# mLSTM gate rows and key transposes inside the projection, input kept on chip, output norm by diagonal matrices; DeltaNet output in two stages

**Trace summary.** The page is one execution under the profiler, slowest core; times in us unless marked ns, Lnnn a source line. Parts: engine busy times, 40 slices in busy tenths (PEclk is TensorE's granted clock), DMA queues, the critical chain, the costliest instruction groups (busy, mean ns, idle before and its releaser), DMA issues.

```text
span 2774.5 us, 34450 instructions
## 1 busy us (share of the span) xinstructions
PE 2436.4 (88%) x13160; PEld 2089.5 (75%) x13160; DVE 1421.4 (51%) x1603; ACT 1127.6 (41%) x1350; POOL 362.4 (13%) x191
## 2 busy tenths in 40 slices
PE   5899599674899999995799659999998999899997
PEld 4667598664899999995587458888886887688885
DVE  2346467434699999996312552262212444343333
ACT  2344554321677777774223232212223651222221
POOL 0100101001455555552000000000000000000000
PEclk9899799886999999998899789999998989899998
DMA  5201000120699999998132003223232001223220
GB/s 199 91 18 44 1 1 1 61 65 0 239 373 382 378 378 378 377 383 308 42 106 91 16 0 107 91 92 106 91 106 76 1 1 63 75 92 101 96 91 38
DMA packets 145018, 357.97 MB, mean 129 GB/s; under 512 B 6576, under 2 KB 82480, under 8 KB 128400
## 3 DMA queue, kind: packets, MB, share of 16 engines
q1 hardware_dynamic: 142736, 346.64, 35.0%
q0 software_dynamic: 2176, 9.83, 0.9%
HBM read 336.52 MB, written 19.92 MB: 128 GB/s over the span
## 4 chain that ended last, share of the span: by engine, by line
PE 77%; DVE 9%; issue 5%; ACT 4%; DMA 3%; DVEq 1%; ACTq 1%; POOLq 0%; POOL 0%; SPq 0%; PEldq 0%
PE PS L332 22%; PE PS L1710 10%; PE PS L349 9%; PE PS L2429 6%; PE PS L2444 6%; PE PS L1696 5%; PE PS L1090 4%; PE PS L2290 2%; PE PS L403 2%; DMA raw<-in_w_down 2%; PE PS L2273 1%; PE PS L2300 1%; DVE wlo L256 1%; PE PS L1554 1%; DVEq L2523 1%
## 5 line engine op out<-in xcount | busy, mean ns | idle before, releaser
L256 DVE TENSOR_TENSOR wlo<-raw,whi 128x2048 fp32r<-128x2048 f32 x246 | 597.4, 2429 | 648.4 <-ACT whi L249 647.8
L249 ACT ACTIVATE whi<-raw 128x2048 fp32r<-128x2048 f32 x246 | 470.5, 1913 | 535.4 <-PE PS L332 180.0
L332 PE MATMUL PS<-act_hi,whi 128*128 128x512 f32 x704 | 274.1, 389 | 3.5 <-DVEq L2523 2.7
L332 PE MATMUL PS<-act_hi,wlo 128*128 128x512 f32 x704 | 273.9, 389 | 0.0
L332 PE MATMUL PS<-act_lo,whi 128*128 128x512 f32 x704 | 273.9, 389 | 0.0
L1674 POOL TENSOR_TENSOR st_lo<-sorted_h,st_hi 128x512 fp32r<-128x512 f32 x64 | 192.8, 3013 | 11.6 <-POOL st_hi L1671 11.6
L349 PE MATMUL PS<-whi,act_hi 128*128 128x512 f32 x448 | 176.1, 393 | 16.0 <-DVEq L2523 16.0
L349 PE MATMUL PS<-wlo,act_hi 128*128 128x512 f32 x448 | 175.3, 391 | 0.0
L349 PE MATMUL PS<-whi,act_lo 128*128 128x512 f32 x448 | 175.3, 391 | 0.0
L256 DVE TENSOR_TENSOR wlo_x<-raw,whi_x 128x2048 fp32r<-128x2048 f32 x64 | 145.8, 2278 | 37.6 <-ACT whi_x L249 37.3
L1710 PE MATMUL PS<-whi,st_hi 128*128 128x256 f32 x520 | 153.1, 294 | 6.9 <-POOL st_lo L1674 6.9
(11 more groups left out here) (523 smaller groups left out, 5249.3 us busy)
## 6 DMA issues: line engine op xcount, KB each, us to landing
raw<-in_w_up SPq DMA_DIRECT2D x80, 1024.0 KB, 6.0
raw<-in_w_down SPq DMA_DIRECT2D x80, 1024.0 KB, 6.4
raw<-in_w_in SPq DMA_DIRECT2D x66, 1024.0 KB, 5.2
raw<-in_w_gate SPq DMA_DIRECT2D x64, 1024.0 KB, 6.7
y_sorted<-y_sb SPq DMA_DIRECT2D x64, 256.0 KB, 5.9
raw<-in_w_out SPq DMA_DIRECT2D x8, 1024.0 KB, 5.1
raw<-in_w_ml SPq DMA_DIRECT2D x4, 1024.0 KB, 4.9
raw<-in_w_sc SPq DMA_DIRECT2D x4, 1024.0 KB, 4.9
```

The costliest lines, as they stand in the source:

```text
L249: nc.scalar.activation(parts(u, wide)[0], raw[:, raw_slot(u), :], ACT.Copy).then_inc(hi_ready, 1)
L256: nc.vector.tensor_tensor(lo, raw[:, raw_slot(u), :], hi.bitcast(F32), ALU.subtract).then_inc(lo_ready, 1)
L332: last = nc.tensor.matmul(ps[:, m, :], a, b, start=(c == 0 and k == 0), stop=(c == KT - 1 and k == 2))
```

**Old kernel.**

| | before |
|---|---|
| median of 3 runs | 2780.7 us |
| the profiled execution: its own time, its span | 2776.36 us, 2774.5 us |
| mean granted TensorE clock | 0.938 |
| TensorE matmul busy | 2436.4 us (88%) |
| VectorE busy | 1421.4 us (51%) |
| ScalarE busy | 1127.6 us (41%) |
| chain that ended last: PE, DVE, ACT, DMA | 77%, 9%, 4%, 3% |

**Reference program.**

```
# layer 1, DeltaNet output (4 heads of 128), joined with the attention's output
o = rms_norm(o, out_norm_g) * silu(zf)
x = x + concatenate([attn, dn], -1) @ w_out            # then a 64-expert MoE

# layer 2
h = rmsnorm(x, norm_mix_g); proj = h @ w_in
b = cumsum(log_sigmoid(f_pre)); dmat = b[t] - b[s] + i_pre[s]    # causal, per head
s = (q . k) * exp(dmat - m_t)
num = s @ v + a_inter * (C q);  den = sum(s) + a_inter * (n . q)
h_tilde = num / max(|den|, exp(-m_t))                  # 4 heads of 256
C, n = decay * C + (w_state * k)^T v, ...
y_ml = head_rmsnorm(sigmoid(ml_o) * h_tilde, ml_norm_g)
merged = sigmoid(g_ml)*(y_ml @ w_ml) + sigmoid(g_sc)*(y_sc @ w_sc) + sigmoid(g_sb)*(y_sb @ w_sb)
x = x + merged @ w_out
x = x + square(relu(rmsnorm(x) @ w_up)) @ w_down;  return rmsnorm(x)
```

**Patch.** DeltaNet output: SiLU is applied to `z` where the projection is evicted, and four stages (norm, gate, transposes, split) become two. `dense` gets a hook for TensorE (`pe_also`), run ahead of each unit. In the mLSTM projection the gate rows (`ml_rows`) and the key transposes (`ml_keys`) become side work of its 16 units, in PSUM banks 4 to 7; the broadcast of `rR` over the partitions, by four matmuls and four ScalarE copies before, goes through DRAM. The mLSTM's work tiles move out of `act_hi` and `act_lo`, so `x` isn't normalised and transposed a second time; two raw weight buffers hold some of them instead, and `branches` loads its units 2 and 3 only when the pairs are done. The squares of `y` are summed by ScalarE inside the pairs, and the output norm becomes a matmul of each tile of `y` with a diagonal matrix of its scales in place of a transpose.

```
 dense(..., pe_also=None)
         def pe_part(pe):
             for j in range(n):
+                if pe_also:
+                    pe_also(pe, j)
                 pe.wait_ge(lo_ready, u0 + j + 1)
 # DeltaNet projection
-        return nc.scalar.activation(z_tok[:, ms, :], ps, ACT.Copy)
+        return nc.scalar.activation(z_tok[:, ms, :], ps, ACT.Silu)
 # DeltaNet output
-    normalise("ndo", ...)
-    gate_z()
-    transposes("tdn", ..., n_c=4, dst_f32=mix_d)
-    split_into("smix", mix, act_hi, act_lo)
+    def gated_norm():
+        def act_part(act, st):
+            for i in range(4):
+                nc.scalar.activation(sq[quarter i], o[quarter i], ACT.Square).then_inc(s_sq, 1)
+            nc.scalar.activation(mix_hi[:, 0:2, :], mix[:, 0:2, :], ACT.Copy).then_inc(s_hi, 1)
+            act.wait_ge(s_var, 1)
+            nc.scalar.activation(inv, ss, ACT.Sqrt).then_inc(s_std, 1)
+            nc.scalar.activation(mix_hi[:, 2:4, :], mix[:, 2:4, :], ACT.Copy).then_inc(s_hi, 1)
+        def dve_part(dve, st):
+            for i in range(4):
+                st(V.tensor_tensor(dn_z[:, i, :], dn_o[:, i, :], z_tok[:, i, :], ALU.mult))
+                dve.wait_ge(s_sq, i + 1)
+                st(V.tensor_reduce(ss[quarter i], sq[quarter i], X_AXIS, ALU.add))
+            st.wait()
+            V.tensor_scalar(ss, ss, 1.0 / DD, EPS, ALU.mult, ALU.add).then_inc(s_var, 1)
+            dve.wait_ge(s_hi, 1)
+            V.tensor_tensor(mix_lo[:, 0:2, :], mix[:, 0:2, :], mix_hi[:, 0:2, :].bitcast(F32), ALU.subtract)
+            dve.wait_ge(s_std, 1)
+            st.then(V.reciprocal(inv, inv))
+            V.tensor_tensor(n, z, inv (broadcast), ALU.mult)
+    gated_norm()
+    with together():
+        add_stage(dve=mix_rest)          # mix_lo[:, 2:4, :]
+        transposes("tdn", ..., n_c=4, dst_hi=mix_hi[:, 4:8, :], dst_lo=mix_lo[:, 4:8, :])
-    dense("wout", ..., "dve", lent=(SPLIT, delta_stage))
+    dense("wout", ..., "dve", mix_hi, mix_lo, lent=(SPLIT, delta_stage))
 # mLSTM projection
-    dense("ml", ..., "act", loaded=RAW)
-    ml_rows()
-    ml_keys()
+    def ml_projection():
+        def pool_part(pool, st):
+            nc.gpsimd.memset(v_aug[:, :, :, DM:VA], 1.0)
+            pool.wait_ge(s_r, 1)
+            pool.dma_start(R_rows, rR[0:HM, :]).then_inc(s_rows[0], 16)
+            pool.wait_ge(s_rows[0], 16)
+            pool.dma_start(Rb[:, :, :], R_rows (broadcast to 128 partitions)).then_inc(s_rows[1], 16)
+        def dve_also(dve, st, j, left):
+            # j 0, 1: gates and log; 2: scans, to rR and rm; 4: ucol, emcol; 5: rlast, wst
...
+        def act_also(act, st, j, left):
+            # j 0: Exp, Ln; 6: Exp of wst and emcol
...
+            elif j >= KEYS:                    # 8 to 15
+                act.wait_ge(s_w, 1)
+                act.wait_ge(s_kt, j - KEYS + 1)
+                for b in range(2):
+                    last = nc.scalar.activation(kw[...], PS[:, bank, ...], ACT.Copy, scale=wst[...])
+                last.then_inc(s_kc, 1)
+        def pe_also(pe, j):
+            # j 3: 8 transposes of gt and lf; 5: 8 of ri and rm
...
+            elif j >= KEYS:
+                if j >= KEYS + 3:
+                    pe.wait_ge(s_kc, j - KEYS - 2)
+                elif j == KEYS:
+                    pe.wait_ge(evac["act"], key_units)
+                for b in range(2):
+                    for k in range(2):
+                        last = nc.tensor.transpose(PS[:, bank, ...], mk[...], ident)
+                last.then_inc(s_kt, 1)
+        dense("ml", ..., "act", loaded=RAW, act_also=..., dve_also=..., pool_part=..., pe_also=...)
+    ml_projection()
-    y_tok, cst, sT, abc in act_hi and act_lo
+    lent = [o_raw + (Stream.n + i) % RAW * UNIT * 4 for i in (2, 3)]
+    y_h = at("y_h", o_b + 16 * KB, [P, HM, TT, DM])
+    cst, abc in lent[0], sT in lent[1]
 # in ml_pair, ScalarE
+            for c in range(TT):
+                for hb, h in enumerate(heads):
+                    act.wait_ge(s_y, 2 * c + hb + 1)
+                    nc.scalar.activation(so[:, c, ...], y_h[:, h, c, :], ACT.Square, accum_out=stat_y[...])
 # mLSTM output norm
-    with together():
-        normalise("ny", yh, ...)
-        normalise("h2bn", x[:, :, :], xn3[:, :, :], ...)
-    transposes("ty", ..., dst_hi=y_hi, dst_lo=y_lo)
-    transposes("h2bt", ...)
+    def normalise_and_turn():
+        # ScalarE: Sqrt; then per c: y_hi[:, c] = Copy(PS[:, c], scale=gain)
+        def dve_part(dve, st):
+            V.tensor_scalar(ss, ss, 1.0 / DM, EPS, ALU.mult, ALU.add).then_inc(s_var, 1)
+            dve.wait_ge(s_std, 1)
+            st.then(V.reciprocal(inv, inv))
+            for i in range(HM * TT):
+                V.tensor_scalar(turn_by[:, i, :], ident, inv[:, i:i + 1], None, ALU.mult).then_inc(s_dg, 1)
+            for c in range(KT):
+                dve.wait_ge(s_h, c + 1)
+                V.scalar_tensor_tensor(ym_lo[:, c, :], PS[:, c, :], col("ml", c), y_hi[:, c, :] ..., ALU.mult, ALU.subtract)
+        def pe_part(pe):
+            for c in range(KT):
+                h, k = divmod(c, 2)
+                pe.wait_ge(s_dg, TT * (h + 1))
+                for tt in range(TT):
+                    last = nc.tensor.matmul(PS[:, c, tt tile], y_h[:, h, tt, k half], turn_by[:, h * TT + tt, :], start=True, stop=True)
+                last.then_inc(s_t, 1)
+    normalise_and_turn()
 # branches
-        part(w_ml, ..., merge_with(sig_w, True), y_hi, y_lo)
+        part(w_ml, ..., merge_with(sig_w, True), y_hi, ym_lo)
-    dense("branches", ..., pool_part=lambda pool, st: nc.gpsimd.memset(sc_z[:, :, 0:2], 0.0)...)
+    dense("branches", ..., pool_part=pads, lent=(SPLIT, mlstm_stage))   # pads: the same, after w_ml's units
```

More of the change, by code:

```diff
@@ L277, in together, with dense @@
                        for e in ("sp", "pe", "act", "dve", "pool") if any(e in m for m in members)})
-    def dense(tag, sources, mode, out_fn, by, acc_hi=act_hi, acc_lo=act_lo, loaded=0, lent=None, act_also=None, dve_also=None, pool_part=None):
+    def dense(tag, sources, mode, out_fn, by, acc_hi=act_hi, acc_lo=act_lo, loaded=0, lent=None, act_also=None, dve_also=None, pool_part=None, pe_also=None):
         u0, n = Stream.n, len(sources)
@@ L1329, in build @@
     dn_n = at("dn_n", o_b + 16 * KB, [P, TT, 512])
-    normalise("ndo", heads128(dn_o), heads128(dn_n), stat_d[:, 0, :], stat_d[:, 1, :], DD, dn_sq[:, :])
-    def gate_z():
-        s_z = local("gz")
-        def act_part(act, st):
-            nc.scalar.activation(dn_z[:, :, :], z_tok[:, :, :], ACT.Silu).then_inc(s_z, 1)
-        def dve_part(dve, st):
-            dve.wait_ge(s_z, 1)
-            nc.vector.tensor_tensor(dn_n[:, :, :], dn_n[:, :, :], dn_z[:, :, :], ALU.mult)
-        add_stage(act=act_part, dve=dve_part)
@@ L1359, in build @@
-    split_into("smix", mix, act_hi, act_lo)
+    mix_hi = at("mix_hi", o_a + 16 * KB, [P, KT, T], F32R)
+    mix_lo = at("mix_lo", o_w + 8 * KB, [P, KT, T], F32R)
+    def gated_norm():
+        s_sq, s_var, s_std, s_hi = local("gn_sq"), local("gn_var"), local("gn_std"), local("gn_hi")
+        o, z, n, sq = heads128(dn_o), heads128(dn_z), heads128(dn_n), dn_sq[:, :].rearrange("p (g w) -> p g w", w=DD)
+        ss, inv = stat_d[:, 0, :], stat_d[:, 1, :]
+        G = TT * HD // 4
+        def act_part(act, st):
+            for i in range(4):
+                nc.scalar.activation(sq[:, i * G:(i + 1) * G, :], o[:, i * G:(i + 1) * G, :], ACT.Square).then_inc(s_sq, 1)
+            nc.scalar.activation(mix_hi[:, 0:2, :], mix[:, 0:2, :], ACT.Copy).then_inc(s_hi, 1)
+            act.wait_ge(s_var, 1)
+            nc.scalar.activation(inv, ss, ACT.Sqrt).then_inc(s_std, 1)
+            nc.scalar.activation(mix_hi[:, 2:4, :], mix[:, 2:4, :], ACT.Copy).then_inc(s_hi, 1)
+        def dve_part(dve, st):
+            V = nc.vector
+            for i in range(4):
+                st(V.tensor_tensor(dn_z[:, i, :], dn_o[:, i, :], z_tok[:, i, :], ALU.mult))
+                dve.wait_ge(s_sq, i + 1)
+                st(V.tensor_reduce(ss[:, i * G:(i + 1) * G], sq[:, i * G:(i + 1) * G, :], X_AXIS, ALU.add))
+            st.wait()
[4 more added lines that the diff above has]
+            st.then(V.reciprocal(inv, inv))
+            V.tensor_tensor(n, z, inv.rearrange("p (g w) -> p g w", w=1).broadcast_to([P, TT * HD, DD]), ALU.mult)
+        add_stage(act=act_part, dve=dve_part)
@@ L1361, in residual_out, with mix_rest @@
+    gated_norm()
+    def mix_rest(dve, st):
+        nc.vector.tensor_tensor(mix_lo[:, 2:4, :], mix[:, 2:4, :], mix_hi[:, 2:4, :].bitcast(F32), ALU.subtract)
+    with together():
+        add_stage(dve=mix_rest)
+        transposes("tdn", lambda tt, c: dn_n[:, tt, c * P:(c + 1) * P], lambda c: col("dn_out"), n_c=4, dst_hi=mix_hi[:, 4:8, :], dst_lo=mix_lo[:, 4:8, :])
     def residual_out(eng, st, j, ps, ms):
@@ L1363, in residual_out @@
         return nc.vector.tensor_tensor(x[:, ms, s], x[:, ms, s], ps, ALU.add)
```

(144 more changed lines are left out.)

**Outcome.** New time over old: 0.9823, so faster.

The changed kernel takes 2730.97 us (median of 4 runs, 2728.78 to 2734.31) where the kernel before took 2780.47 (median of 4, 2776.38 to 2784.22). The ratio is 0.9823, with a 95% interval of 0.9806 to 0.9841: 49.5 us less. The profiled execution took 2729.66 us with a span of 2727.9, 46.6 less than the span of 2774.5 before.

A forecast was written before the change was run, and what follows sets the result against it. The prediction took the kernel, where changed, to be bound by chains between large products while TensorE mostly waits. Savings of 8.5 us (DeltaNet output), 19 (gate rows, keys) and 18.5 (output norm) sum to 46: 2735 us, between 2724 and 2749.

The forecast's parts named there:

- The DeltaNet's output: Last state's first square to first matmul with w_out: 22.7 us become 14, so 8.5 us go.
- Gate rows and keys: After the mLSTM projection's last split: 30.3 us become side work, 11 us of TensorE work are added, 19 us go.
- the price of a key transpose: In the mLSTM projection: 32 key and 8 gate transposes at between 0.23 us and 345 ns each.
- neither ScalarE nor VectorE would hold the units back: In the mLSTM projection: both engines have room for the gate rows and keys as side work; TensorE hasn't.
- the one wait for an eviction that was allowed for: In the mLSTM projection: one wait counted, with all the added transposes, within 11 us.
- The output norm: From the end of the pairs to branches: 33.0 us become 14.5, so 18.5 us go.
- The 32 multiplications with diagonals: In the output norm: 32 matmuls take 8 us.
- The 0.2 us for a diagonal: In the output norm: four diagonals at 0.2 us each.
- a table load and the squares: In the mLSTM pairs: squares add 0.5 us to each pair, a table load about 1 us to the first.
- The way to the other side: In the mLSTM projection: side work delays each of 16 units' splits by 5 us, 80 us return, 2815 us; slower at 0.03.

**Why the prediction was right.**

The main cause of the 49.5 us: stages that were short chains over the engines, in which TensorE mostly waited, were shortened or moved under a product. Put back one at a time they bring back stages of 10.3 us (DeltaNet's output, with the clock of the product behind it), 21.3 (gate rows and keys), 13.8 (a second norm and transposition of the input) and 5.6 (the output norm in its old form), together 51.0 us. (The four kernels themselves took 17.5, 23.0, 17.0 and 6.0 us more. The 12.5 us above the stages lie outside the parts that were changed and have no cause that was isolated.) The forecast was 2735 us and 46 us less; it was right for this reason, but that it came within 4 us is in part luck: its terms were off on both sides.

- The DeltaNet's output was to go from 22.7 to 14 us. It went from 23.0 to 14.5 by the chain, and the 8.5 us were met. Not foreseen: the product behind it gained 1.6 us. It had begun with a granted clock of 0.85 in its first 11 us, behind 6.9 idle us of TensorE, and begins at 1.00 since, behind 1.6. With the old stages put back alone it began at 0.83.
- Gate rows and keys: 30.3 us were to go and 11 to come back as TensorE work in the projection. The 30.2 went, and only 6.9 came back. The step that was mis-sized is the price of a key transpose, taken as 0.23 to 0.345 us. The 345 ns are the mean length of an instruction in a pipelined row; the same row has 5.3 us for all 32, which is 0.17 us each, at the low clock. Between the units one follows another after 0.11 us (0.44 us for four). So the net was 23.3 us and not 19. That neither ScalarE nor VectorE would hold the units back was right: a unit takes 10.9 us as before, and the one wait for an eviction that was allowed for took 1.0.
- The output norm: 33.0 us were to become 14.5, about 12.3 for the stage and 2 that the pairs lose. The stage alone took 14.5, and the pairs lost 3.1, so 15.4 us went and not 18.5; that the stage met the 14.5 is chance. Two sizes were off. The 32 multiplications with diagonals took 9.7 us at a granted clock of 0.76, not 8: the trace has 64 records for them, two for each float32 matmul, and one for each transpose. (The 0.2 us for a diagonal stood in none of the rows that it was taken from, but was met: 0.89 us for four.) And the first pair was 2.5 us longer, where 1.5 were allowed for a table load and the squares. The squares cost each pair the 0.5 us that were forecast (the second went from 27.2 to 27.7 us); the rest is the clock. The first pair follows 5.3 idle us of TensorE, and comes at a granted clock of 0.62 for its scores, which take 6.5 us and hide the table load. Before, the key transposes stood between the two.
- With 21 matmuls without use in those idle 5.3 us the scores took 3.8 us and the first pair 29.0 at a clock of 1.00, so the clock is what held it up. What is left against the 27.7 us that a pair takes at this clock in the changed kernel is the load of the table for the exponential, 1.28 us, which now stands in the chain.
- Within the norm's gain the input kept on chip is the large part: with its second norm and transposes put back alone the stages took 13.8 us more (the kernel 2748.0 us in place of 2731.0), with the old form of the norm of `y` put back alone 4.0 us more, and 1.6 in the product behind it (2736.9 us).
- The way to the other side, 5 us lost at each of the projection's 16 units and 80 in all, didn't come about: the projection went from 174.4 to 181.3 us, and of the 6.9 some 6.2 are the transposes and the wait between its units.

The errors nearly cancel: 4.3 us too little for the rows and keys and 1.6 for the product, 3.1 too much for the norm and the pairs, and 1.7 lost in `branches` and behind. Of these 1.7, 1.0 is in the four units of the product with `w_ml`, which read the low part of `y` from its new tile (11.13 us each in place of 10.88); why they are slower stays open, and so does the other 0.7.

The Trainium skill, in "TensorE: Matmul & The Clock Gate", section "Part 1: The HAM clock gate", says that the gate goes by how busy TensorE has been recently and that the moment of the change varies. The traces agree with the first: the low stretch at the first pair stands behind 5.3 idle us and is absent with them filled, and the product with `w_out` began at 0.85 and 0.83 behind 6.9 idle us and at 1.00 behind 1.6. The idle time alone doesn't tell the clock of the next stage, though: `branches` began at 1.00 in the kernel before, 2.3 idle us behind 32 transposes, and at 0.85 with the old norm of `y` put back, 2.2 idle us behind 32 transposes. That the moment varies no run here was made to show.

**What to carry to other kernels.**

In a kernel that goes from product to product, add up the stages in between in which the engine of the products waits: a chain of 30 us there, moved under a product whose other engines have room, gains its length less what it adds to that product, here 6.9 us, and less what its neighbour loses in clock, here 2. Look first for work whose result is still to be had: a second norm of the input cost 14 us for nothing but the space that it lay in. Price added matmuls by the distance of their starts in a full stretch and not by the mean length of a record, and look at what a moved stage had done for the clock of its neighbours.

**What the runs showed of the hardware that was not expected.**

- The low clock moved, in the one profile that there is of it. With the idle stretch ahead of the first pair filled, the first pair ran at a granted clock of 1.00 (29.0 us in place of 31.4), and the second, the same instructions as before, went from 1.00 to 0.89 (31.0 us in place of 27.7). Work added to hold the clock gained nothing: 2734.5 us beside 2732.7.
- Behind the DeltaNet's output, 8.5 us shorter than it was, the product starts at a higher clock: 1.00 in the first 11 us in six of six profiled executions, against 0.83 and 0.85 in the two with the longer stages. TensorE stands idle ahead of it for 1.6 us in the one and 6.9 in the other; that this idle time is the cause was not tried by itself.
- A float32 transpose of 128x128 costs 0.11 us at the full clock between matmuls, and is one record; a float32 matmul of the same shape is two.
- Broadcasting 4x512 numbers to 128 partitions through DRAM landed 4.8 us after its issue, beside a write of the rows to DRAM before it; by four matmuls and four copies it had held the chain for 9.1 us (7.05 and 2.06).
- The experts' part, which the change doesn't touch and in which the DMA engines are busy for 90% of the time, took from 638.7 to 646.3 us in the eight profiled executions, 639.5 and 639.0 in the two of the changed kernel. Those 7.6 us are as much as the smaller parts of this change are worth, so those were read from their stages.
